# GLA gate fronts taken into the levels of the part ahead, and the norms at the change from GLA to MLA taken together

### What does this kernel compute?

```python
def gla_branch(pq, pk, pv, pad, s0, a2, ab, norm_g):
    for d in range(2):                      # forward and backward in time
        g = log_sigmoid(pad @ a2[d] + ab[d]) / 16.0
        o, s = gla_chunk_scan(*seqs, s0[:, d])
    ...
    o = rmsnorm(outs[0] + outs[1], norm_g)

# inside gla_chunk_scan, per chunk
b = cumsum(g)
inter = (q * exp(b)) @ s
att[t, s] = sum_d q[t, d] * k[s, d] * exp(b[t] - b[s])      # s <= t
s = s * exp(b_last) + (k * exp(b_last - b)).T @ v

# at the start of the MLA branch
q = rmsnorm(ml_qd, qn_g) @ wq_up
ckv = rmsnorm(ml_kvd, kvn_g)
```

### What does the change do?

- The front of each part is split off and done ahead: that of (0,0) before the last items at the end of RWKV, each other one during the part before it. PE computes `gx` behind attention level 5, DVE takes its first half in level 5, and ACT does Exp and Ln after the last level; DVE does the scan and the differences before `attention(7)` (for d = 1) or after the copies of `g_near` (for part (1,0)); ACT computes the decays after the level unit's gate.
- The `GLA_KEYS` unit of part (1,0) is projected after `go` of pair 0, ahead of its sums of squares and of the turned values of pair 1. The other three keep their place on PE; on ACT and DVE their gate work goes into the levels.
- In a part DVE takes the chunk states (`states`) after level 1 and the unit's gate after level 2; both stood ahead of the levels. The keys' product now stands before the queries'. The last two multiplications of the norm of pair 0 (`scaled`) follow the first two levels of (1,0).
- At the change to MLA the sums of squares of pair 1 follow those of MLA, one merge unit (`MLA_MERGE[1]`) is projected there and no longer after the first `head_qk`, and ACT takes the four roots as four Ln and then four Exp. `scaled(1)` moves on DVE to behind the norm of `ckv`.

```diff
 GLA_KEYS = {(0, 0): ("gg", 1), (0, 1): ("mg", 0), (1, 0): ("mg", 1), (1, 1): ("mg", 2)}
 GLA_LEVEL = {(0, 0): ("gg", 2), (0, 1): ("gg", 3), (1, 0): ("mg", 3), (1, 1): ("ma", 4)}
+PARTS = ((0, 0), (0, 1), (1, 0), (1, 1))
 MLA_MERGE = [("ma", n) for n in (0, 1, 2, 3, 5, 6, 7)]
 QCOLS = (slice(0, 96), slice(64, 192))
 QROWS = (slice(0, 96), slice(0, 128))
-AT_PAIR = [MLA_MERGE[1:3], MLA_MERGE[3:4], MLA_MERGE[4:6], MLA_MERGE[6:7]]
+AT_PAIR = [MLA_MERGE[2:3], MLA_MERGE[3:4], MLA_MERGE[4:6], MLA_MERGE[6:7]]
...
-        g_osqs, g_os, g_rs = [g_osq, g_d], [g_o, g_x], [g_ax, g_z]
+        g_os = [g_o, area(9600, T)]
+        def g_osqs(p):
+            return g_osq, (g_m[0] if p == 0 else g_e[0])
...
@@ -969,28 +974,42 @@
                         beat()
                 if l + 1 < DEPTH:
                     mod_turn(l + 1, MOD_GROUPS - 1)
-                for it in END_ITEMS:
-                    project(l, it)
-                for it in REST_ITEMS:
-                    pe.wait_ge(dve_rwkv_done.sem, dve_rwkv_done[l])
-                    project(l, it)
-                for p in range(2):
+                def front(p, d):
+                    at = ticket(pe, ("gx", l, p, d), 2, "dve")
+                    w = small[0:16, SM["gla_a2"] + 256 * d + P * p:SM["gla_a2"] + 256 * d + P * p + P]
+                    wide(at, w, item("misc")[0:16, :]).then_inc(filled.sem, filled.mark(("gx", l, p, d)))
+                def values_turned(p):
                     pe.wait_ge(act_e.sem, act_e[(l, "gv", 2 * p + 1)])
                     for h in range(2):
                         at = ticket(pe, ("gvt", l, p, h), 2, "act")
                         for i in range(NT):
                             last = tr(psum[:, at + P * i:at + P * i + P], item("gv", 2 * p + h)[:, P * i:P * i + P])
                         last.then_inc(filled.sem, filled.mark(("gvt", l, p, h)))
+                def square_sums(p):
+                    for h in range(2):
+                        pe.wait_ge(dve_gosq.sem, dve_gosq[l, p, h])
+                        sums(("goss", l, p, h), ones, [g_osqs(p)[h]], by="act")
+                front(0, 0)
+                for it in END_ITEMS:
+                    project(l, it)
+                for it in REST_ITEMS:
+                    pe.wait_ge(dve_rwkv_done.sem, dve_rwkv_done[l])
+                    project(l, it)
+                values_turned(0)
+                for p in range(2):
                     for d in range(2):
-                        at = ticket(pe, ("gx", l, p, d), 2, "dve")
-                        w = small[0:16, SM["gla_a2"] + 256 * d + P * p:SM["gla_a2"] + 256 * d + P * p + P]
-                        wide(at, w, item("misc")[0:16, :]).then_inc(filled.sem, filled.mark(("gx", l, p, d)))
-                        project(l, GLA_KEYS[p, d])
+                        if (p, d) != (1, 0):
+                            project(l, GLA_KEYS[p, d])
                         pe.wait_ge(dve_ki.sem, dve_ki[l, p, d])
                         at = ticket(pe, ("kit", l, p, d), 2, "act")
@@ -1038,6 +1057,8 @@
                             last.then_inc(filled.sem, filled.mark(("att", l, p, d, j)))
                             if (p, d) in GLA_LEVEL:
                                 project_some(l, GLA_LEVEL[p, d], [j] if j < 6 or d == 0 else [6, 7])
+                            if j == 5 and (p, d) != PARTS[-1]:
+                                front(*PARTS[2 * p + d + 1])
...
@@ -1055,10 +1076,10 @@
                                 last = mm(psum[:, outs[h] + P * i:outs[h] + P * i + P], g_vt[:, 5 * h + i, :],
                                           g_att[d][:, 5 * h + i, :], False, d == 1)
                         last.then_inc(filled.sem, filled.mark(("go", l, p, h)))
-                    for h in range(2):
-                        pe.wait_ge(dve_gosq.sem, dve_gosq[l, p, h])
-                        sums(("goss", l, p, h), ones, [g_osqs[h]], by="act")
+                    if p == 0:
+                        project(l, GLA_KEYS[1, 0])
+                        square_sums(0)
+                        values_turned(1)
...
@@ -1075,6 +1096,8 @@
                 pe.wait_ge(dve_kvsq.sem, dve_kvsq[l])
                 sums(("kvss", l), ones, [m_sq[2]])
+                square_sums(1)
+                project(l, MLA_MERGE[1])
                 pe.wait_ge(act_e.sem, act_e[(l, "misc", 0)])
...
@@ -1209,6 +1232,17 @@
                 ins.then_inc(act_e.sem, act_e.mark(key))
                 act.wait_ge(act_e.sem, act_e[key])
                 return nc.scalar.activation(out, out, ACT.Exp, scale=-0.5)
+            def rstds(items):
+                for key, out, scale, eps, done in items:
+                    act.wait_ge(filled.sem, filled[key])
+                    at = place(key)
+                    nc.scalar.activation(out, psum[:, at:at + T], ACT.Ln, bias=con[:, C_BIAS + eps:C_BIAS + eps + 1],
+                                         scale=scale).then_inc(act_e.sem, act_e.mark(key))
+                for key, out, scale, eps, done in items:
+                    act.wait_ge(act_e.sem, act_e[key])
+                    nc.scalar.activation(out, out, ACT.Exp, scale=-0.5).then_inc(done.sem, done.mark(*key[1:]))
...
@@ -1396,33 +1430,48 @@
                             rstd(("ovar", l, q // 5 - 1), t_sw, 1.0 / 64, 1).then_inc(act_ors.sem, act_ors.mark(l, q // 5 - 1))
                         beat()
-                for it in END_ITEMS + REST_ITEMS:
-                    project(l, it)
-                for p in range(2):
+                def front(p, d):
+                    act.wait_ge(dve_gax.sem, dve_gax[l, p, d])
+                    nc.scalar.activation(g_ax, g_ax, ACT.Exp, scale=-1.0).then_inc(act_step.sem, act_step.mark())
+                    act.wait_ge(act_step.sem, act_step.n)
+                    nc.scalar.activation(g_ax, g_ax, ACT.Ln, bias=con[:, C_BIAS + 3:C_BIAS + 4]).then_inc(act_gln.sem, act_gln.mark(l, p, d))
+                def decays(p, d):
+                    act.wait_ge(dve_gz.sem, dve_gz[l, p, d])
+                    z = g_b if d == 0 else g_z
+                    nc.scalar.activation(g_ek, g_d if d == 0 else z, ACT.Exp, scale=1.0 / 16)
+                    nc.scalar.activation(g_eq, z if d == 0 else g_d, ACT.Exp, scale=1.0 / 16)
+                    nc.scalar.activation(g_dec[:, :], g_b[:, P - 1::P], ACT.Exp, scale=1.0 / 16).then_inc(act_gexp.sem, act_gexp.mark(l, p, d))
+                def values_turned(p):
                     for h in range(2):
                         act.wait_ge(filled.sem, filled[("gvt", l, p, h)])
                         at = place(("gvt", l, p, h))
                         copy(("gvt", l, p, h), g_vt[:, 5 * h:5 * h + 5, :].rearrange("p a b -> p (a b)"),
                              psum[:, at:at + T])
+                def roots(p):
+                    return [(("goss", l, p, h), g_osqs(p)[h], 1.0 / P, 0, act_grs) for h in range(2)]
+                front(0, 0)
+                decays(0, 0)
+                for it in END_ITEMS + REST_ITEMS:
+                    project(l, it)
+                values_turned(0)
+                for p in range(2):
                     for d in range(2):
-                        act.wait_ge(dve_gax.sem, dve_gax[l, p, d])
-                        nc.scalar.activation(g_ax, g_ax, ACT.Exp, scale=-1.0).then_inc(act_step.sem, act_step.mark())
-                        act.wait_ge(act_step.sem, act_step.n)
-                        nc.scalar.activation(g_ax, g_ax, ACT.Ln, bias=con[:, C_BIAS + 3:C_BIAS + 4]).then_inc(act_gln.sem, act_gln.mark(l, p, d))
-                        act.wait_ge(dve_gz.sem, dve_gz[l, p, d])
-                        z = g_b if d == 0 else g_z
-                        nc.scalar.activation(g_eq, z if d == 0 else g_d, ACT.Exp, scale=1.0 / 16)
-                        nc.scalar.activation(g_ek, g_d if d == 0 else z, ACT.Exp, scale=1.0 / 16)
-                        nc.scalar.activation(g_dec[:, :], g_b[:, P - 1::P], ACT.Exp, scale=1.0 / 16).then_inc(act_gexp.sem, act_gexp.mark(l, p, d))
-                        project(l, GLA_KEYS[p, d])
                         act.wait_ge(filled.sem, filled[("kit", l, p, d)])
                         at = place(("kit", l, p, d))
                         copy(("kit", l, p, d), g_kit[:, :, :].rearrange("p a b -> p (a b)"), psum[:, at:at + T])
                         for j in range(7):
                             act.wait_ge(dve_lvl.sem, dve_lvl[l, p, d, j])
                             nc.scalar.activation(g_e[j % 2], g_e[j % 2], ACT.Exp, scale=1.0 / 16).then_inc(act_le.sem, act_le.mark(l, p, d, j))
+                            if j == 1 and (p, d) != (1, 0):
+                                project(l, GLA_KEYS[p, d])
...
                                         g_att[d][rows, :, 32 * qb:32 * qb + 32].rearrange("p (h i) x -> p h i x", h=2),
                                         src.rearrange("p h (i x) -> p h i x", i=NT), ACT.Copy)
```

(139 more changed lines are left out.)

### What did one profiled run look like?

One profiled execution on the slowest core, in us unless ns is written; L12 is line 12 of the kernel. 1 busy time (PEld: TensorE's weight loads), 2 busy tenths in 40 slices (PEclk: granted clock), 3 DMA queues, 4 the chain that ended last, 5 costly groups with the idle time before them and its releaser, 6 DMA issues.

```text
span 2876.1 us, 68114 instructions
## 1 busy us (share of the span) xinstructions
PE 2639.6 (92%) x30092; PEld 1578.9 (55%) x30092; DVE 1201.6 (42%) x3073; ACT 988.7 (34%) x2110; POOL 28.6 (1%) x58
## 2 busy tenths in 40 slices
PE   8999899899978889999999999999988788999997
PEld 2555555555555455555555656656655455555554
DVE  1455555454456334111124555555445634421112
ACT  1343444443354444100014445444344445320000
POOL 0000000000000000000000000000000000000000
PEclk9999999999988999999999999999999899999998
DMA  8111111101110000222321000000010000012221
GB/s 312 45 36 43 46 38 42 46 34 46 54 31 28 23 8 23 97 73 67 94 87 38 24 20 25 26 24 26 24 39 24 28 31 8 23 54 67 73 75 63
DMA packets 35924, 141.33 MB, mean 49 GB/s; under 512 B 4592, under 2 KB 4624, under 8 KB 35248
## 3 DMA queue, kind: packets, MB, share of 16 engines
q1 hardware_dynamic: 31968, 115.82, 12.4%
q0 software_dynamic: 3664, 21.14, 2.1%
HBM read 129.97 MB, written 6.98 MB: 48 GB/s over the span
## 4 chain that ended last, share of the span: by engine, by line
PE 73%; ACT 8%; DVE 6%; issue 3%; POOL 0%; ACTq 0%; DVEq 0%
PE psum L563 69%; PE psum L566 4%; ACT tmp L1492 1%; DVE tmp L1525 1%; ACT tmp L1216 1%; DVE tmp L1517 1%; DVE tmp L1514 1%; ACT acts L1216 1%; ACT L1211 1%; DVE tmp L1521 0%; ACT L1303 0%; DVE tmp L1863 0%; ACT L1413 0%; ACT tmp L1207 0%; DVE tmp L1614 0%
## 5 line engine op out<-in xcount | busy, mean ns | idle before, releaser
L563 PE MATMUL psum<-hT,ring 128*128 128x128 f32 (+1 forms) x3904 | 1197.0, 450 | 12.2 <-DVE hT L1522 7.6
L563 PEld LDWEIGHTS psum<-hT,ring 128*128 128x128 f32 x3904 | 584.2, 193 | 374.2 <-issue 349.9
L563 PE MATMUL psum<-tmp 64*32 64x32 f32 (+7 forms) x9984 | 583.6, 249 | 67.4 <-DVE tmp L1517 24.2
L563 PEld LDWEIGHTS psum<-tmp 64*32 64x32 f32 (+4 forms) x9984 | 444.2, 136 | 194.9 <-issue 74.6
L1216 ACT ACTIVATE acts<-psum 128x128 f32<-128x128 f32 (+4 forms) x378 | 120.7, 334 | 528.0 <-PE psum L563 527.9
L1216 ACT ACTIVATE tmp<-psum 128x512 f32<-128x512 f32 (+6 forms) x366 | 183.9, 504 | 231.3 <-PE psum L566 190.9
L563 PEld LDWEIGHTS psum<-acts 32*32 32x32 f32 (+2 forms) x12480 | 142.6, 107 | 214.6 <-issue 106.0
L563 PE MATMUL psum<-acts 32*32 32x32 f32 (+2 forms) x12480 | 184.3, 195 | 36.8 <-issue 16.0
L563 PE MATMUL psum<-acts,ring 128*128 128x512 f32 (+1 forms) x768 | 210.8, 434 | 0.0
L566 PE MATMUL psum<-con_sb,tmp 128*128 128x128 f32 x760 | 129.4, 287 | 62.0 <-DVE tmp L1517 29.1
L1517 DVE TENSOR_TENSOR tmp<-tmp,psum 128x640 f32<-128x640 f32 x32 | 26.3, 821 | 375.4 <-ACT tmp L1504 205.6
(11 more groups left out here) (159 smaller groups left out, 1996.3 us busy)
## 6 DMA issues: line engine op xcount, KB each, us to landing
ring<-units SPq DMA_DIRECT2D x218, 512.0 KB, 3.5
small_sb<-small POOLq DMA_DIRECT2D x2, 3072.0 KB, 11.6
hT<-xT POOLq DMA_DIRECT2D x1, 2560.0 KB, 12.4
tmp<-xT POOLq DMA_DIRECT2D x8, 320.0 KB, 4.5
x_keep<-hT POOLq DMA_DIRECT2D x8, 320.0 KB, 4.6
tmp<-x_keep POOLq DMA_DIRECT2D x8, 320.0 KB, 3.4
yT<-acts POOLq DMA_DIRECT2D x8, 320.0 KB, 3.2
new_rw<-tmp POOLq DMA_DIRECT2D x8, 128.0 KB, 2.2
```

What stands on the lines that cost most here:

```text
L563: return nc.tensor.matmul(out, lhsT, rhs, start=start, stop=stop, skip_group_check=True)
```

### What were the times without the change?

| what | value |
|---|---|
| time before, median of 3 (lowest to highest) | 2876.8 us (2872.22 to 2880.01) |
| the profiled execution: time, span | 2877.9 us, 2876.1 us |
| PE busy | 2639.6 us (92%) |
| PE weight load busy | 1578.9 us (55%) |
| DVE busy | 1201.6 us (42%) |
| ACT busy | 988.7 us (34%) |
| mean granted TensorE clock | 0.969 of full speed |
| chain that ended last | PE 73%, ACT 8%, DVE 6%, issue 3% |
| the four GLA parts of layer 0 | about 750 to 957 us; the same again in layer 1 |

### Faster or slower?

Run time stayed within half a per cent, down by 0.49%.

The kernel takes 2861.95 us (median of 5, 2858.62 to 2864.77) against 2876.8 us before: ratio 0.9951, 95% interval 0.994 to 0.9962. It is faster by 14.9 us, half a per cent, where 41.8 us were forecast.

A forecast was written before the change was run, and what follows sets the result against it. PE was taken to bound the kernel. Per layer, 23 us of waits and 5 us of slow matmuls saved, less 6 us for states and 2 us at MLA's opening: about 20 us, 40 in two; 2835 us, range 2810 to 2862.

The forecast's parts named there:

- The front, done ahead, frees about 10 us of the 15.4 us a layer before the turned keys: Before the turned keys in GLA: PE's waits of 15.4 us a layer fall by about 10 us with the front ready.
- The first attention level waits 8 us less: Before the first attention level of GLA's parts: PE's waits, most of 12.2 us a layer, fall by 8 us.
- The wait for the normed latent, ahead of MLA's value and key products, falls by 5 of 6.0 us: PE's wait for the normed latent, 6.0 us a layer, falls by 5 us.
- MLA's opening loses a unit's cover, 2 us: MLA's opening loses one 8.89 us unit, partly covered by DVE's 6.1 us wait for PE; cost about 2 us a layer.
- The states hold the PSUM banks that the next level wants, 6 us a layer: In GLA's four parts, states moved behind level 1 hold PSUM banks: about 1.5 us a part, 6 us a layer lost.
- DVE stays just under PE in a part: In a GLA part DVE is busy 26.68 of 39.33 us, so it stays just under PE's 31.90 us.
- The way to end slower: DVE paces GLA's levels, parts stay at 39 us, MLA loses up to 6 us a layer: 2889 us; slower, chance 0.03.
- Slow matmuls give back 5 us a layer: In the GLA parts, projection matmuls slow behind PE's waits (four take 2.50 us, later 1.35) give back about 5 us a layer.

### Why the direction was right and the size wrong

The main cause of the small gain is two new waits of PE inside the attention levels, each three times a layer, which gave back almost all that the earlier fronts had won. PE waits 5.6 to 6.0 us for DVE to take a gate out of PSUM, and 2.64 us for the operands of level 6. Before the change PE was idle 85.3 us in the GLA stage of both layers (from the end of RWKV's work on PE to MLA's first turned probabilities), after it 79.4 us; with the gate's product ahead of the levels again and the next part's gate product one level earlier on PE it was idle 43.8 us, and the kernel took 2807.86 us and not 2861.95. That 2861.95 us still lies at the very edge of the stated range, 2810 to 2862 us, is luck: the forecast had the first of these waits wrong and the second not at all.

GLA runs in four parts a layer. The key unit is the weight block that PE projects at the head of a part, the level unit the one whose pieces stand between its attention levels 0 to 7.

- **"The front, done ahead, frees about 10 us of the 15.4 us a layer before the turned keys": right.** That wait went to nothing; at the third part PE now waits 4.24 us for ACT, where it had waited 0.79 us, as ACT takes the roots of pair 0 before it copies the turned values (`[4.24 <-ACT tmp L1250]` at 862.97 us). Net 12.0 us in the first layer; in the second the wait had been 13.6 us, and the net is 10.2 us.
- **"The first attention level waits 8 us less": right.** Four waits of 2.69 us became 1.66, 0.24, none and 0.24 us: 8.6 us.
- **"The wait for the normed latent, ahead of MLA's value and key products, falls by 5 of 6.0 us": right,** it went altogether. ACT took four Ln and then four Exp with one table load for each four, and one more merge unit stands there on PE. The stage has 11 ACT table loads less in each layer, 37 before and 26 after, 28 us over both at 1.28 us each: eight by the grouped roots, three because the front's Exp now follows the levels' Exp. ACT was busy 239.7 us there and is busy 209.2 us.
- **"MLA's opening loses a unit's cover, 2 us": near what was measured.** DVE had waited 6.1 us there for PE and now waits 1.8 us, and no wait of PE appeared that the kernel before had not. Behind the opening, from its first turned probabilities to the output projection, MLA took 169.5 and 168.6 us in the two layers before and 170.1 and 170.4 us after, about 1 and 2 us more.
- **"The states hold the PSUM banks that the next level wants, 6 us a layer": the step that failed.** It looked for the cost in the right resource and charged the wrong operation, at a third of the size; no row or run shows the 1.5 us a part that it was made of. No wait of PE in any of the six profiles is for the states. The kernel's own helper `ticket` hands PSUM out here as four pairs of banks, the one handed out longest ago first. In the first part the unit projected at its head takes banks 6 and 7; the turned keys, the state products and the first level take the three other pairs; and the unit whose pieces follow the levels gets banks 6 and 7 again. In the second and the fourth part key unit and level unit share a pair in the same way. They shared it before the change as well. A pair is free when DVE has taken the gate out of it, and the change moved that product from ahead of the levels to behind level 2, while PE needs the pair right behind level 0. Hence 5.6 to 6.0 us of standing, three times a layer, 17.7 us. With the product (and ACT's sigmoid) put back ahead of the levels, the kernel took 2829.9 us, 32 us less. With the states put back instead it took 2870.88 us, 9 us more. The states do lengthen each wait for the gate, by 1.6 to 1.7 us, as DVE does them first; but ahead of the levels they made the first level wait 2.69 us or more again.
- **A second cost was not in the forecast at all.** DVE has the first half of the next front in level 5, ahead of the operands of level 6; PE has the product that feeds it behind level 5 and that level's piece. DVE stands 4.07 us for PE in the first part, and then PE 2.64 us for DVE, three times a layer, 7.9 us. With the product one level earlier on PE the wait was 0.55 us and the kernel took 2837.48 us, 24.5 us less.
- **"DVE stays just under PE in a part": right,** but a sum of busy time does not show in which order DVE frees what PE wants, and that order was the cost. The way to end slower, DVE as the pace of the levels, was not what happened: with both waits mended the first part took 34.28 us at the same 26.7 us of DVE work. The parts did grow, from 38.60 to 42.39 us for the first, but by the place of two operations, not by the amount of work.
- **"Slow matmuls give back 5 us a layer": too high, 2.9 us.** The busy time of PE for the same matmuls fell from 431.45 to 425.63 us over both layers. The granted clock in the stretch of the first part was 0.84 and had been 0.94, in that of the third 0.83 and 0.85, between the levels of 1.2 and 2.4 GHz. With the gate's product ahead of the levels the busy time was 421.16 us, without the wait ahead of level 6 412.11 us, with both 404.44 us.

The sum for the first layer: 12.0, 8.6 and 6.0 us were freed, 26.6 us against 23 forecast; 17.7 and 7.9 us, together 25.6 us, came back against 8 forecast. Three waits of 0.7 us at the sums of squares went as well, and small gaps make up the rest. In the second layer 24.7 us were freed and 25.7 us came back. PE's idle time fell by 4.2 and 1.8 us, its busy time by 3.7 and 2.1 us: 11.8 us over both layers. The medians differ by 14.9 us and the two profiled executions by 19.3 us. Outside the stage MLA is the 1 to 2 us a layer longer, and the rest is the spread of single executions: ahead of the stage of layer 0, where the change moved no work of PE, the six kernels needed 734.7 to 739.7 us, the one before 739.4 us and the changed one 734.7 us. The forecast's own sum, 40 us less than 2876.8 us, is 2837 us, where it named 2836 and then 2835 us.

### What carries over to other kernels?

When work moves deeper into a loop, list what each moved operation releases, not only what it costs: here 0.81 us of DVE work, three times a layer, held a PSUM pair, and the place of that product and its sigmoid was worth 32 us. With buffers handed out in turn, count the requests from one use of a pair to its next, here four; the release has to be done before PE comes to that request. And where two in-order streams feed each other, put the producer in its stream at least one step ahead of where the consumer has the result in its own; one level earlier on PE turned a wait of 4.07 us on DVE into 1.97 us and one of 2.64 us on PE into 0.55 us.

### What did the runs show of the chip?

A wait of PE can cost more than its length. Shortening the wait ahead of level 6 by 2.09 us in six places is 12.5 us of idle time, and it saved 24.5 us, as PE's busy time for the same matmuls fell by 13.5 us. Behind the wait of 2.64 us four projection matmuls took 2.50 us, nearly the two to one of TensorE's levels of 1.2 and 2.4 GHz against the 1.35 us that they took behind the 0.55 us that was left. It is not a fixed price: taking away the waits of 5.6 to 6.0 us for the gate cut the idle time by 27.0 us and the busy time by only 4.5 us. Waits of 0.84 and 1.67 us still stood ahead of the same four matmuls of the first part, and they still took 2.33 us. The Trainium skill, "TensorE: Matmul & The Clock Gate", section "What's actually happening", says that the throttled state is the default and that activity releases it; the slow matmuls behind these waits agree.

ACT loaded a table at each change between Ln and Exp, 1283 ns each, so that taking the roots by function, all Ln and then all Exp, saved eight loads a layer. The loads by line in the GLA stage of layer 0, first before (L1207 is the Ln of a root, L1211 its Exp), then of the changed kernel (L1241 is the grouped Ln, L1245 the grouped Exp; the root at the end of RWKV stays by itself, one load for each of its two functions):

```profile
L1207 ACT ACT_TABLE_LOAD x7 | 9.0, 1283 | 0.1
L1211 ACT ACT_TABLE_LOAD x7 | 9.0, 1283 | 0.1
```

```profile
L1241 ACT ACT_TABLE_LOAD x2 | 2.6, 1283 | 0.0
L1245 ACT ACT_TABLE_LOAD x2 | 2.6, 1283 | 0.0
```

The Trainium skill, "ScalarE: Activation LUTs", section "What ACT_TABLE_LOAD costs", gives about 1283 ns for the load, and the rows agree. The Trainium skill, "ScalarE: Activation LUTs", section "Table sets: the hidden batching unit", has Ln followed by Exp in one set, with one load for both; here a load stands ahead of each, so grouping by function was what paid.
